# Order of two ScalarE jobs in a slot of the mixing stage: sigmoids of a later step ahead of the high part of the split weights

### What does this kernel compute?

```python
def block(args):                        # stick-breaking attention, one block of queries
    z = jnp.einsum('bhqd,bhkd->bhqk', qi, k) * scale
    log_beta = jax.nn.log_sigmoid(z)
    log_keep = jnp.where(mask, jax.nn.log_sigmoid(-z), 0.0)
    later = lax.cumsum(log_keep, axis=3, reverse=True) - log_keep
    a = jnp.where(mask, jnp.exp(log_beta + later), 0.0)
    return jnp.einsum('bhqk,bhkd->bhqd', a, v)

def step(state, inp):                   # DeltaNet, one chunk; u, w come from a triangular solve
    v_new = u_i - w_i @ state
    o_i = q_i @ state + qk_i @ v_new
    state = state * jnp.exp(gl_i) + k_i.T @ v_new
```

### What does the change do?

The body of a slot on ScalarE, with the two conditions that skip a job at the very end left as they were. What runs ahead of the first slot is unchanged.

```diff
                     for n in range(NS):
+                        if more or n + WEIGHTS < NS:
+                            weights(head, n + WEIGHTS)
                         if more or n + SPLIT < NS:
                             high(head, n + SPLIT)
-                        if more or n + WEIGHTS < NS:
-                            weights(head, n + WEIGHTS)
                         if more and n in K_AT:
                             act.wait_ge(z_done, head * NS + K_USED[K_AT[n]])
                             k_part(head + 1, K_AT[n])
```

### What did one profiled run look like?

How to read it: one execution, slowest core, us unless ns; L and a number is a source line. 1 busy time by engine, 2 the same in 40 slices (tenths; PEclk the granted TensorE clock), 3 DMA queues, 4 the chain that set the end, 5 groups by cost and what they waited for, 6 DMA issues and landing times. The chain is left out here.

```text
span 3985.6 us, 47159 instructions
## 1 busy us (share of the span) xinstructions
PE 3504.5 (88%) x15832; PEld 2531.0 (64%) x15833; DVE 1577.3 (40%) x2203; ACT 1431.6 (36%) x2724; POOL 839.5 (21%) x779
## 2 busy tenths in 40 slices
PE   7999999999878888889896999986599999999980
PEld 5778888888767777778775445544455555555550
DVE  5445000000078888888886243444311111111116
ACT  4552101010076767676765021122122232222222
POOL 5111111111143433443332211110011010101010
PEclk8999999999989999999998999886699999999995
DMA  5111222221222111211111511211484565667828
GB/s 187 65 62 65 79 79 75 68 79 63 75 61 58 35 41 45 58 42 34 45 31 61 197 55 50 105 42 51 182 295 179 204 246 187 246 252 259 305 111 342
DMA packets 240005, 470.27 MB, mean 118 GB/s; under 512 B 22641, under 2 KB 101489, under 8 KB 231537
## 3 DMA queue, kind: packets, MB, share of 16 engines
q1 hardware_dynamic: 221136, 400.14, 29.5%
q0 software_dynamic: 18720, 68.17, 4.5%
HBM read 365.51 MB, written 102.76 MB: 117 GB/s over the span
## 5 line engine op out<-in xcount | busy, mean ns | idle before, releaser
L1075 POOL TENSOR_TENSOR C_att<-C_sig,C_prod 128x512 f32<-128x512 f32 (+2 forms) x320 | 336.8, 1058 | 517.4 <-DVE C_prod L1138 405.5
L351 PE MATMUL B_bank_acc<-h_h_hi,B_w_hi 128*128 128x512 f32 x1376 | 371.2, 392 | 0.0
L351 PE MATMUL B_bank_acc<-h_h_lo,B_w_hi 128*128 128x512 f32 x1376 | 367.8, 389 | 0.0
L351 PE MATMUL B_bank_acc<-h_h_hi,B_w_lo 128*128 128x512 f32 x1376 | 367.8, 389 | 0.0
L2032 PE MATMUL G_bank_g<-w_wg,G_hT 128*128 128x512 f32 x704 | 322.1, 612 | 45.0 <-issue 27.6
L2037 PE MATMUL G_bank_u<-w_wu,G_hT 128*128 128x256 f32 x1408 | 311.1, 379 | 0.0
L2049 PE MATMUL G_bank_y<-w_wd,G_aT 128*128 128x512 f32 x704 | 309.4, 592 | 0.0
L2037 PEld LDWEIGHTS G_bank_u<-w_wu,G_hT 128*128 128x128 f32 x1408 | 267.6, 190 | 55.1 <-issue 21.0
L351 PEld LDWEIGHTS B_bank_acc<-h_h_hi,B_w_hi 128*128 128x128 f32 x1376 | 258.3, 188 | 57.0 <-issue 3.8
L351 PEld LDWEIGHTS B_bank_acc<-h_h_hi,B_w_lo 128*128 128x128 f32 x1376 | 258.3, 188 | 53.8
L351 PEld LDWEIGHTS B_bank_acc<-h_h_lo,B_w_hi 128*128 128x128 f32 x1376 | 258.3, 188 | 53.8
(11 more groups left out here) (314 smaller groups left out, 5973.4 us busy)
## 6 DMA issues: line engine op xcount, KB each, us to landing
w_wg<-in_we_gate_dram SPq DMA_DIRECT2D x32, 2048.0 KB, 10.6
w_wu<-in_we_up_dram SPq DMA_DIRECT2D x32, 2048.0 KB, 15.5
w_wd<-in_we_down_dram SPq DMA_DIRECT2D x32, 2048.0 KB, 21.2
proj_d<-B_cols_area SPq DMA_DIRECT2D x44, 1024.0 KB, 4.4
B_w<-in_w_in_dram SPq DMA_DIRECT2D x44, 512.0 KB, 4.5
E_gates<-proj_d SPq DMA_DIRECT2D x16, 1024.0 KB, 7.9
H_y<-y_d SPq DMA_DIRECT2D x16, 1024.0 KB, 20.8
C_d_qkvT<-proj_d SPq DMA_DIRECT2D x16, 768.0 KB, 4.7
```

Of the source, the lines that this page charges most:

```text
L351: last = nc.tensor.matmul(acc[s][j][:, :], x[s][:, k, :], y[:, k, j * BLK:(j + 1) * BLK], start=(k == 0 and n == 0), stop=(k == KD - 1 and ...
L1075: nc.gpsimd.tensor_tensor(att[s % NATT][:, first:BLK], sig[s % NSIG][:, first:BLK], prod[s % NPROD][:, first + 1:BLK + 1], ALU.mult).then_ ...
```

### How long did it take before?

| what | value |
|---|---|
| time, median of 3 | 3986.35 us (3984.93 to 3990.15) |
| the profiled execution: time, span | 3987.29 us, 3985.6 us |
| granted TensorE clock, mean | 0.934 |
| TensorE busy | 3504.5 us, 88% |
| VectorE busy | 1577.3 us, 40% |
| ScalarE busy | 1431.6 us, 36% |
| GpSimd busy | 839.5 us, 21% |
| from 1400 to 1560 us, in the mixing: TensorE, VectorE, ScalarE busy | 142.07, 134.47, 111.94 of 160 us |

### What did the forecast say?

TensorE was taken to set the pace in the mixing stage. Two to three shifts a head of 0.2 to 0.5 us, partly given back, made about 0.5 us times eight heads, 4 us: 3982 us, range 3966 to 3998.

### What happened to the run time?

Change in run time: +0.55%.

The changed kernel takes 4010.01 us (median of 5 runs, 4004.04 to 4013.48) where the kernel before takes 3986.35 us in the same comparison: a ratio of 1.0055 with a 95% interval of 1.0041 to 1.007, so it is slower by some 24 us.

A forecast was written before the change was run, and what follows sets the result against it.

The forecast's parts named there:

- The gain from earlier sigmoids: Mixing slots where ScalarE is behind: TensorE's 87.3 us second-sigmoid wait shrinks, two to three shifts a head, 0.2 to 0.5 us each.
- given back through the low part: At a head's start, TensorE's transposes wait for the later low part, so of 0.5 us only 0.2 us may remain.
- about 0.5 us a head, times eight heads, 4 us: Whole mixing stage: net gain of the separate shifts a head, the first largely given back through VectorE.
- The way to the other side: 96 level slots: later predicated copies make TensorE wait 0.15 us more each, 14 us, giving 3996 us; slower had chance 0.25.
- nothing is lost where ScalarE is ahead: Slots with ScalarE ahead: the sigmoids fill its wait for TensorE's value matmuls, so no loss.

### Why was the prediction wrong?

The mixing runs in slots, 40 for each of eight heads. In a slot ScalarE makes two sigmoids and the high copy (the rounded high part of the attention weights), and VectorE makes the low part from the high copy. Behind that VectorE does its DeltaNet job: at the end of each level of the triangular solve, two predicated copies, X and then XT, which TensorE's matmuls of the next level read.

**The main cause.** In slots in which ScalarE starts late, the high copy now ends up to 0.96 us later, behind two sigmoids. VectorE works in order and takes the low part ahead of its DeltaNet job, so both predicated copies of a level come later, and TensorE's next level matmuls wait for them (in one slot also its transposes, for the low part itself). This costs time in five slots of a head (7, 11, 27, 31 and 35), right behind ScalarE's DeltaNet copies (Sdec, kd, Y). With the new order in these five slots alone the kernel took 4012.59 us, and with the old order put back in them alone 3988.69 us, where the kernel before took 3988.16 us. The wait of TensorE's weight loads for XT was 40.8 and 20.2 us in these two, and 20.0 us in the kernel before. TensorE's clock is not the cause: in the slots that grew most (8, 28, 32 and 36) it was granted in full in both kernels.

**The gain from earlier sigmoids was right.** The step said that TensorE's wait for the second sigmoid, 87.3 us, would shrink by up to 0.5 us at a time, in two or three places of a head. The wait shrank to 71.1 us. A head's first slot became 0.90 us shorter and the one behind the second table load 0.48 us; after what the slots behind them gave back, everything outside the six slots that lost (8, 12, 13, 28, 32 and 36) gained 0.74 us a head. Of that 0.25 us is slot 35's, one of the five slots of the main cause. The other slots gained 0.49 us a head, 4 us over eight heads: the prediction's "about 0.5 us a head".

**That much would be given back through the low part was right, too.** The prediction let 0.2 of 0.5 us remain at a head's start, since the transposes behind two scores matmuls would wait for the later low part. Of the 0.90 us won in slot 0 half was lost again by slot 5. Behind the second table load the two slots after the gain grew by 0.86 us together, more than the 0.48 us won. A part of this is TensorE's clock, whose share was not measured apart: in the second of them the granted clock was 0.82 in the mean before and 0.73 after. TensorE's direct wait for the low part rose from 12.9 to 29.6 us. But this is not the loss: with the old order back in the five slots that wait was still 28.8 us, and the time that of the kernel before.

**The step that failed is the sum, "about 0.5 us a head, times eight heads, 4 us".** It set a price on VectorE's delay at the start of a head and behind table loads only, and none in the likeliest case for the slots of the DeltaNet's levels. They cost 3.50 us a head, 28 us: 3.50 - 0.74 = 2.76 us a head, 22 us over eight heads, against 23.7 us measured. The way to the other side that the prediction named was the true one, later predicated copies in the level slots, but sized at 0.15 us in each of 96 slots, 14 us. The real loss is not even: nothing behind most level slots, and 0.62 to 0.95 us in slots 8, 28, 32 and 36. TensorE's matmuls do list 11.8 us more of waits for XT (8.0 to 19.8 us), near those 14 us, but that is chance: the list leaves out what its weight loads wait (20.0 to 40.8 us), and slots 8 and 12 grew by 0.62 and 0.24 us with no matmul wait in them.

**How it could have been read.** In the kernel before, in the slot behind the kd copies, VectorE was idle 1.69 us before its low part, waiting for the high copy. From there low part, the subtraction for the next head's q and both predicated copies ran without a gap, and the matmul that needs them started 0.06 us behind. A chain without a gap passes on all of a delay. The total that the prediction used, 51.5 us of VectorE waits (58 of them), hides that some of these waits begin such a chain. The Trainium skill says in PSUM — Partial Sum Buffer, under Engine vs sequencer instructions, that the queues of ScalarE, VectorE and GpSimd are strictly first in, first out. The traces agree: in every kernel here the predicated copies start behind the low part, however long that one waits.

**That nothing is lost where ScalarE is ahead was right.** Slots 5 to 7, 9 to 11, 14 to 17, 29 to 31, 33 and 34 kept their lengths to 0.05 us.

### What carries over to other kernels?

When two jobs of an in-order engine change places, price the later one by the queue of the engine that consumes it: what stands behind it there, and whether that queue was already waiting for it. Look at those slots where the engine is late for reasons of its own, one at a time, since means over all slots mix those with slack and those without. And if a wait is only moved by reordering the consumer's jobs, its sum of work behind the late start is the limit. An order chosen slot by slot (high copy first in the five slots, sigmoids first in the others) took the loss away here (3988.69 us against 3988.16 us of the kernel before), but its small gains did not show in the time either.

### What did the runs show of the hardware?

In slot 26 TensorE's weight loads wait 1.83 us for weights that GpSimd makes. In the kernel before, the granted clock was 1.00 in a stretch of 3 us soon behind that wait. In the kernel with the old order put back in the five slots it was 0.59 over the 3.6 us right behind the same wait, and a DeltaNet group of 8 weight loads took 2.04 us and not 1.09. Weight loads of TensorE in both, the kernel before first:

```profile
1604.96 0.42 PEld L785 LDWEIGHTS C_bank_t<-all_const,C_att 128*128 128x128 f32 x4 [1.83 <-POOL C_att L1075]
...
1605.70 1.09 PEld L817 LDWEIGHTS C_bank_b<-C_d_X,C_d_AT 128*128 128x128 f32 x8
```

```profile
1606.22 0.42 PEld L785 LDWEIGHTS C_bank_t<-all_const,C_att 128*128 128x128 f32 x4 [1.83 <-POOL C_att L1077]
...
1607.03 2.04 PEld L817 LDWEIGHTS C_bank_b<-C_d_X,C_d_AT 128*128 128x128 f32 x8
```

So the clock does not follow from the last wait alone. In this slot it fell in four of eight heads of that execution, at about 1.45 us each, in four with the changed kernel's q subtraction moved behind VectorE's DeltaNet job, and in two with the high copy between the sigmoids. It fell in none of the kernel before, of the changed kernel and of the one with the new order in five slots only. The Trainium skill, TensorE: Matmul & The Clock Gate, HAM oscillation, tells of the clock falling back where matmuls stand in bursts with waits between them. The rows agree in kind; why it fell in some of these executions and not in others stays open.
